# Wider weight rows and larger loads in a streaming encoder step on eight cores

## The chip, the cores and the metric

The kernel runs on all eight cores of one Trainium2 chip. The metric is the time of one execution in microseconds (us), that of the slowest core. Every core reads the whole weight matrix from memory for itself and computes 64 tokens; the cores exchange nothing.

## The reference

One layer of a hybrid encoder in float32, model width 2048, for 256 prompt frames and 64 sample frames. What is computed, cut to what matters:

```
z  = rmsnorm(h) @ w_in                      # 2048 -> q 1024, k 256, v 256, u 1024, g_a 2048, g_b 2048
a  = window_attention(q, k, v) @ w_branch_a # 64-frame chunks, this chunk and the one before
b  = (group_maps(pool_mix(u)) * pool_scale) @ w_branch_b
h += (sigmoid(g_a) * a + sigmoid(g_b) * b) @ w_out
h += square(relu(rmsnorm(h) @ w_up)) @ w_down          # 2048 -> 8192 -> 2048
h += sigmoid(rmsnorm(h) @ w_ple_gate) * rmsnorm(p @ w_ple_proj)
y  = rmsnorm(h)
```

The outputs are y, the last keys and values, and the last inputs of the pooling branch. The weights are 242 MB; each core multiplies them with only 64 tokens (128 for k, v and u, which need the chunk before as well).

## The kernel before, in words

The host lays out the weights as one stream: 128 rows (one for each partition of the on-chip memory), 473,088 float32 columns, in the order in which TensorE needs them (ORDER, line 53). A slot is 1024 columns of all 128 rows, 0.5 MB (0.5243 MB in units of a million bytes); the stream has 462 slots, numbered 0 to 461. Stage by stage they are: P 0 to 3 (the embedding projection), Q0 to 11, KV to 19, Q1 to 27, GA0 to 35, U0 to 43, GA1, GA2, U1, GA3, GB0 to GB2, B, GB3 to 109, the branch products WA and WB to 141, OUT to 173, UP to 301, DOWN to 429, GATE to 461.

In device memory the stream is cut into units (line 757): a unit holds UNIT columns of all 128 rows, row after row, so a row of a unit is contiguous. Before, UNIT is 21,504 columns: 22 units, rows of 84 KB. A load (list LOADS, lines 85 to 89, issued by load(n), lines 294 to 303, all on SyncE's queue) copies a stretch of columns of one unit into the ring `raw`. Before, 142 loads of 3 slots (1.5 MB) take 12 KB out of each 84 KB row; from slot 426 on there are 34 loads of one slot (4 KB a row) and 4 of half a slot (2 KB a row).

The ring holds 27 slots. Load n is issued once TensorE has used every slot whose place it overwrites: `freed(n)` (line 108) turns the load's end less RING into a number of slots, and SyncE waits for the semaphore `used`, which TensorE raises at the end of each slot (line 380). TensorE (from line 316) goes through the slots in order. In products() (line 359) it waits until the load with the slot's columns has landed in full, and multiplies: two matmuls side by side on halves of the array (lines 376, 377), or one of full width for KV and U (line 370). After a slot come the side jobs that JOBS_AFTER hangs on it (side_job, line 382): among them the fold of a finished panel (line 448), which needs the small matrix `pair`. GpSimd makes `pair` (line 462) out of `con`, a table of constants. The first fold stands right behind slot 1, and TensorE works strictly in order.

`con` comes on the other queue, ScalarE's (lines 560 to 567), which issues in this order: the gains (52 KB), the two halves of x (512 KB each, 128 rows of 4 KB), `con` (256 KB, 128 rows of 2 KB), the cached keys and the history. Beside them the weights run on SyncE's queue. Each transfer of 128 rows is spread over 16 DMA engines, 8 rows for each.

The last panels GATE are narrower (GATE_PANELS, line 40), so that little is left behind the last slot: the fold, sigmoid, gating, the last norm and the store of y.

Of the kernel before, what the change touches and what calls it, by code (L numbers as in the profile page):

```python
# [32 lines left out]
PER_PAIR = KA // NPAIR  # L33
QUAD = 4 * T
PANEL = 512
UNIT = 21504
BIG = 3072
SLOT = 1024

GATE_PANELS = ((0, 512), (512, 512), (1024, 512), (1536, 256), (1792, 128), (1920, 128))  # L40
# [3 lines left out]
Y_POOL = (12, 16)  # L44


RING = 27 * SLOT
ACCS = 4
SIDES = 4
ZS = 4  # L50
# [29 lines left out]
COLUMNS = SLOTS * SLOT  # L80
UNITS = COLUMNS // UNIT
assert _at == UNITS * UNIT


LOADS = []
while not LOADS or LOADS[-1][1] < COLUMNS:
    _begin = LOADS[-1][1] if LOADS else 0
    _left = (COLUMNS - _begin) // SLOT
    LOADS.append((_begin, _begin + (BIG if _left > 36 else SLOT if _left > 2 else SLOT // 2)))


WINDOWS = ()
# [3 lines left out]
def load_with(column):  # L96

    return sum(begin <= column for begin, _ in LOADS) - 1
# [9 lines left out]
def freed(n):  # L108

    return -(-(LOADS[n][1] - RING) // SLOT)  # L110

assert all(LOADS[n - LOAD_SEMS][1] <= freed(n) * SLOT for n in range(LOAD_SEMS, len(LOADS)))
assert all(begin // RING == (end - 1) // RING for begin, end in LOADS)

# [73 lines left out]
def encoder_step(nc, x, p_in, gains_in, consts, cache, hist, weights, y, kv_out, pool_out):  # L190
    ctx = ExitStack()
    with ctx:  # L192
        def sb(name, cols, rows=P, on=ctx):
            return on.enter_context(nc.sbuf_tensor(name, [rows, cols], F32))
# [3 lines left out]

        raw = sb("raw", RING)

# [78 lines left out]
        def landing(n):  # L279

            return raw_in[n % LOAD_SEMS], 16 * (n // LOAD_SEMS + 1)
# [11 lines left out]
        def _(sp):  # L293
            def load(n):
                begin, end = LOADS[n]
                u, at = divmod(begin, UNIT)
                if freed(n) > 0:
                    sp.wait_ge(used, freed(n))
                gate = gate_of(n)
                if gate is not None:  # L300
                    sp.wait_ge(*landing(gate))
                nc.sync.dma_start(raw[:, begin % RING:begin % RING + end - begin],
                                  weights[u * P:(u + 1) * P, at:at + end - begin]).then_inc(raw_in[n % LOAD_SEMS], 16)
# [12 lines left out]
        def _(pe):  # L316
            seen = {}

            def need(s, v):
                if seen.get(id(s), 0) < v:  # L320
                    pe.wait_ge(s, v)
                    seen[id(s)] = v

            def stationary(stage, j, k):

                if stage == "P":
                    need(p_loaded, 16)
                    return p_raw[:, k * T:(k + 1) * T]
                if stage in WIDE:
                    need(x_ready[0], 1)  # L330
                    need(x_ready[1], 1)
                    return x_st[:, k * P:(k + 1) * P]
                if stage in ("Q", "GA", "GB"):
                    need(x_ready[0], 1)
                    return x_st[:, k * P + T:(k + 1) * P]
                if stage == "B":
                    need(*taken(("D", k // 4)))
                    st = d_st
                elif stage == "WA":
                    need(*taken(("O", 0)))  # L340
                    st = a_st
                elif stage == "WB":
                    need(*taken(("B", k // 4)))
                    st = b_st
                elif stage == "OUT":
                    need(mixed, k // 4 + 1)
                    st = st_b
                elif stage == "UP":
                    need(h_gain, k // 4 + 1)
                    st = st_a  # L350
                elif stage == "DOWN":
                    need(hid_ready, k // 4 + 1)
                    st = hid
                else:
                    need(h_gain, k // 4 + 5)
                    st = st_b
                return st[:, k * T:(k + 1) * T]

            def products(slot):
                blocks, i, at = BLOCKS[slot], 0, slot * SLOT  # L360
                while i < len(blocks):
# [5 lines left out]
                    need(*landing(load_with(at + (1 + side_by_side) * cols - 1)))  # L367
                    w = raw[:, at % RING:at % RING + cols]
                    if not side_by_side:
# [4 lines left out]
                    first, last = k % depth == 0, k % depth == depth - 2  # L374
                    w2 = raw[:, at % RING + cols:at % RING + 2 * cols]
                    nc.tensor.matmul(acc[n % ACCS][0:T, col:col + cols], stationary(stage, j, k), w, start=first, stop=last)  # L376
# [452 lines left out]
```

## Time and profile before

| | before |
|---|---|
| time, median of 3 runs | 739.87 us (738.5 to 740.21) |
| time of the profiled execution | 739.28 us |
| its span, first to last instruction, slowest core (3) | 737.5 us (the eight cores: 734.5 to 737.5) |
| TensorE busy | 565.7 us, 77% |
| bytes moved by one core | 245.06 MB, mean 332 GB/s |

The profile is of one execution, and the rows below are those of core 3. 1.8 us of the execution's time lie outside its span. Times in the rows are in us from the span's start unless marked ns. PE is TensorE's matmul, PEld its weight load, DVE is VectorE, ACT ScalarE, POOL GpSimd, SP SyncE; SPq and ACTq are queues on which transfers are issued.

### The profile page before, as it was taken

The numbers are of one execution on the slowest core, as the hardware profiler recorded it, in microseconds if no ns is written. First come the engines' busy times: TensorE is split into PE (matmuls) and PEld (weight loads), VectorE is DVE, ScalarE is ACT, GpSimd is POOL, SyncE is SP. The second block draws the span as 40 slices with busy tenths as digits, with TensorE's granted clock in tenths as the row PEclk, the third lists the DMA queues.
The fourth block names the chain that finished last, engine by engine and source line by source line (L and its number), as shares of the span: only waits on it lengthen the run. The fifth ranks groups of instructions, "written<-read, shape, count | busy, mean of one in ns | idle before, by whom it ended". The sixth has DMA issues, their size and how long they took to land.

```text
span 737.5 us, 5595 instructions; the slowest of 8 cores (734.5 to 737.5 us)
## 1 busy us (share of the span) xinstructions
PE 565.7 (77%) x2428; PEld 210.4 (29%) x2428; DVE 66.7 (9%) x155; ACT 71.0 (10%) x136; POOL 10.5 (1%) x15
## 2 busy tenths in 40 slices
PE   1599999999988877677777877676776767667774
PEld 0344444444433322222222322221121211212223
DVE  0420300000010112000000000000010100101114
ACT  1221210011100001000010101000000000000111
POOL 0020000000000000000000000000000000000001
PEclk9998899899998999999998999999899998999997
DMA  8999999999999999999999999999999999999993
GB/s 238 340 336 346 339 340 347 337 340 334 339 346 341 347 343 347 334 344 335 345 345 346 343 339 344 337 342 343 346 343 341 343 331 345 343 348 332 327 327 109
DMA packets 27384, 245.06 MB, mean 332 GB/s; under 512 B 3200, under 2 KB 3712, under 8 KB 9184
## 3 DMA queue, kind: packets, MB, share of 16 engines
q1 hardware_dynamic: 26352, 242.69, 96.6%
q10 hardware_dynamic: 1008, 2.02, 0.9%
q8 instruction: 19, 0.31, 0.2%
q14 instruction: 5, 0.04, 0.0%
HBM read 243.85 MB, written 0.85 MB: 332 GB/s over the span
## 4 chain that ended last, share of the span: by engine, by line
DMA 72%; PE 26%; DVE 1%; ACT 0%; issue 0%; ACTq 0%; DVEq 0%; POOL 0%
DMA raw<-in_weights 69%; PE acc L376 15%; PE acc L370 6%; DMA con<-in_consts 3%; PE side L448 3%; PE side L426 1%; PE side L417 0%; PE acc L377 0%; ACT att L541 0%; PE side L441 0%; PE side L432 0%; DVEq L192 0%; ACT z L506 0%; ACTq L563 0%; DVE att L617 0%
## 5 line engine op out<-in xcount | busy, mean ns | idle before, releaser
L376 PE MATMUL acc<-raw,hid 128*64 128x512 f32 x256 | 129.7, 645 | 59.6 <-DMA raw<-in_weights 59.6
L376 PE MATMUL acc<-raw,st_a 128*64 128x512 f32 x256 | 126.6, 627 | 51.8 <-DMA raw<-in_weights 49.8
L377 PE MATMUL acc<-raw,hid 128*64 128x512 f32 x256 | 129.8, 646 | 0.0
L377 PE MATMUL acc<-raw,st_a 128*64 128x512 f32 x256 | 126.8, 628 | 0.0
L376 PE MATMUL acc<-raw,st_b 128*64 128x512 f32 (+2 forms) x160 | 64.7, 527 | 22.3 <-DMA raw<-in_weights 21.5
L377 PE MATMUL acc<-raw,x_st 128*64 128x512 f32 x160 | 80.5, 647 | 0.0
L376 PE MATMUL acc<-raw,x_st 128*64 128x512 f32 x160 | 80.5, 647 | 0.0
L448 PEld LDWEIGHTS side<-pair,z 128*128 128x128 f32 x416 | 59.2, 218 | 59.7 <-issue 59.4
L376 PEld LDWEIGHTS acc<-raw,hid 128*64 128x64 f32 x256 | 33.2, 143 | 150.9 <-DMA raw<-in_weights 96.5
L448 PE MATMUL side<-pair,z 128*128 128x64 f32 x416 | 66.2, 309 | 11.5 <-POOL pair L462 9.5
L376 PEld LDWEIGHTS acc<-raw,st_a 128*64 128x64 f32 x256 | 32.0, 141 | 129.7 <-DMA raw<-in_weights 64.1
L377 PE MATMUL acc<-raw,st_b 128*64 128x512 f32 (+2 forms) x160 | 64.8, 528 | 0.0
L370 PE MATMUL acc<-raw,x_st 128*128 128x512 f32 x96 | 47.8, 652 | 0.0
L506 ACT ACTIVATE z<-acc,fac 128x512 f32<-128x512 f32 (+2 forms) x32 | 21.1, 660 | 220.2 <-PE acc L377 218.8
L506 ACT ACTIVATE z<-acc 128x512 f32<-128x512 f32 x22 | 13.1, 597 | 269.1 <-PE acc L377 269.1
L376 PEld LDWEIGHTS acc<-raw,st_b 128*64 128x64 f32 x160 | 18.2, 138 | 61.6 <-DMA raw<-in_weights 36.0
L377 PEld LDWEIGHTS acc<-raw,hid 128*64 128x64 f32 x256 | 33.2, 143 | 0.0
L376 PEld LDWEIGHTS acc<-raw,x_st 128*64 128x64 f32 x160 | 21.3, 145 | 40.8 <-issue 39.8
L377 PEld LDWEIGHTS acc<-raw,st_a 128*64 128x64 f32 x256 | 32.0, 141 | 0.0
L370 PEld LDWEIGHTS acc<-raw,x_st 128*128 128x128 f32 x96 | 19.1, 206 | 24.6 <-issue 24.6
L668 DVE TENSOR_TENSOR hid<-act_of 128x256 f32<-128x256 f32 x16 | 6.8, 426 | 184.6 <-ACT act_of L550 184.6
L377 PEld LDWEIGHTS acc<-raw,x_st 128*64 128x64 f32 x160 | 21.3, 145 | 0.0
(109 smaller groups left out, 264.8 us busy)
## 6 DMA issues: line engine op xcount, KB each, us to landing
raw<-in_weights SPq DMA_DIRECT2D x142, 1536.0 KB, 37.6
raw<-in_weights SPq DMA_DIRECT2D x34, 512.0 KB, 19.8
xt<-in_x ACTq DMA_DIRECT2D x2, 512.0 KB, 16.2
raw<-in_weights SPq DMA_DIRECT2D x4, 256.0 KB, 16.7
out_y<-sig SPq DMA_DIRECT2D x2, 192.0 KB, 2.4
con<-in_consts ACTq DMA_DIRECT2D x1, 256.0 KB, 24.6
out_kv_out<-kv ACTq DMA_DIRECT2D x1, 256.0 KB, 10.1
cached<-in_cache ACTq DMA_DIRECT2D x1, 128.0 KB, 27.7
```

The costliest lines, as they stand in the source:

```text
L370: mm = nc.tensor.matmul(acc[n % ACCS][:, :], stationary(stage, j, k), w, start=k == 0, stop=k == depth - 1)
L376: nc.tensor.matmul(acc[n % ACCS][0:T, col:col + cols], stationary(stage, j, k), w, start=first, stop=last)
L377: mm = nc.tensor.matmul(acc[n % ACCS][T:P, col:col + cols], stationary(stage, j, k + 1), w2, start=first, stop=last)
L426: mm = nc.tensor.matmul(out[rows, i * KEYS:(i + 1) * KEYS], q[rows, c * T:(c + 1) * T], kt[rows, p * KEYS:(p + 1) * KEYS], start=True, sto ...
L448: mm = nc.tensor.matmul(out[:, c * T:(c + 1) * T], z_of(n)[:, c * P:(c + 1) * P], pair[:, :], start=True, stop=True)
L506: nc.scalar.activation(z_of(n)[:, 0:cols], acc[n % ACCS][:, 0:cols], ACT.Copy, scale=scale).then_inc(evacuated, 1)
L668: nc.vector.tensor_tensor(quad(hid, j), of, of, ALU.mult).then_inc(hid_ready, 1)
```

## The change

The stream is cut into units of 7 slots: 66 units with rows of 28 KB. A load takes a whole unit, which is one contiguous stretch of 3.5 MB, and the ring has 28 slots, so four such loads. The last two units are taken in pieces of 4, 3, 3, 2, 1 and 1 slots, which start at slots 448, 452, 455, 458, 460 and 461, so there are 64 loads of 7 slots and 6 smaller ones, 70 in place of 180. Order, arithmetic, side jobs and the transfers on ScalarE's queue stay as they are.

```diff
-UNIT = 21504
-BIG = 3072
+UNIT = 7 * 1024
 SLOT = 1024
...
-RING = 27 * SLOT
+RING = 28 * SLOT
...
     _left = (COLUMNS - _begin) // SLOT
-    LOADS.append((_begin, _begin + (BIG if _left > 36 else SLOT if _left > 2 else SLOT // 2)))
+    LOADS.append((_begin, _begin + {14: 4, 10: 3, 7: 3, 4: 2}.get(_left, 1 if _left < 7 else 7) * SLOT))
```

Load 4 (slots 28 to 34) now waits until slots 0 to 6 are used, load 5 until slots up to 13 are, and load n until slots up to 7(n - 3) - 1 are.

## Rows read from the trace of the kernel before

**Rows 1.** The page: the span in 40 slices, and the packets.
```profile
PE   1599999999988877677777877676776767667774
...
GB/s 238 340 336 346 339 340 347 337 340 334 339 346 341 347 343 347 334 344 335 345 345 346 343 339 344 337 342 343 346 343 341 343 331 345 343 348 332 327 327 109
DMA packets 27384, 245.06 MB, mean 332 GB/s; under 512 B 3200, under 2 KB 3712, under 8 KB 9184
```

**Rows 2.** The page: shares of the chain that ended last.
```profile
DMA 72%; PE 26%; DVE 1%; ACT 0%; issue 0%; ACTq 0%; DVEq 0%; POOL 0%
```

**Rows 3.** That chain in order of time: start, length, what.
```profile
2.15 24.61 DMA con<-in_consts
...
422.42 1.08 PE side L448 x8
...
589.21 38.96 DMA raw<-in_weights
...
710.93 16.74 DMA raw<-in_weights
```

**Rows 4.** Busy time by stretch: start:end, length, engines, clock, DMA, GB/s.
```profile
0.00:18.40 18.40, 3.68 (x8) 0.77 (x8) 1.39 (x2) 2.45 (x3) 1.15 (x5) 1.00 0.84 239
18.40:36.90 18.50, 9.61 (x34) 6.07 (x36) 8.29 (x13) 3.92 (x7) 0.32 (x1) 1.00 1.02 340
36.90:55.30 18.40, 18.40 (x59) 7.57 (x60) 4.16 (x11) 4.23 (x7) 4.25 (x2) 0.97 0.99 335
55.30:110.00 54.70, 53.02 (x195) 23.04 (x194) 8.37 (x19) 10.82 (x29) 0.00 (x0) 0.89 1.00 342
...
203.00:664.00 461.00, 337.68 (x1446) 113.61 (x1445) 25.96 (x60) 29.29 (x54) 0.00 (x0) 0.94 1.00 342
...
682.00:700.00 18.00, 13.97 (x62) 4.42 (x64) 2.68 (x9) 2.56 (x4) 0.85 (x1) 1.00 1.00 329
700.00:719.00 19.00, 14.37 (x76) 5.27 (x74) 2.75 (x7) 2.14 (x4) 0.85 (x1) 1.00 0.99 327
```

**Rows 5.** Idle time of PE from 203 to 664 us: total, times, longest.
```profile
PE acc L376 <- DMA raw<-in_weights: 120.1, 84, 2.7
```

**Rows 6.** Transfers by line, KB each, us to landing.
```profile
raw<-in_weights SPq DMA_DIRECT2D x142, 1536.0 KB, 37.6
...
xt<-in_x ACTq DMA_DIRECT2D x2, 512.0 KB, 16.2
...
p_raw<-in_p_in SPq DMA_DIRECT2D x1, 64.0 KB, 2.7
```

**Rows 7.** Start of the timeline: start, length, what [idle before <-releaser].
```profile
14.73 1.23 DVE L694 TENSOR_TENSOR x_st<-xt,gain 128x1024 f32<-128x1024 f32 x1 [13.72 <-DMA xt<-in_x]
...
20.59 1.23 DVE L694 TENSOR_TENSOR x_st<-xt,gain 128x1024 f32<-128x1024 f32 x1 [4.64 <-DMA xt<-in_x]
...
26.82 0.32 POOL L462 TENSOR_TENSOR pair<-con 128x64 f32<-128x64 f32 x1 [25.14 <-DMA con<-in_consts]
...
27.29 1.94 PE L448 MATMUL side<-pair,z 128*128 128x64 f32 x8 [9.51 <-POOL pair L462]
...
43.20 0.82 PE L376 MATMUL acc<-raw,x_st 128*64 128x512 f32 x1
```

**Rows 8.** Timeline, SP alone, from 104 to 105 us.
```profile
104.52 0.33 SPq L302 DMA_DIRECT2D raw<-in_weights  x1
```

**Rows 9.** Timeline of PE around a wait.
```profile
250.35 0.61 PE L376 MATMUL acc<-raw,st_b 128*64 128x512 f32 x1 [2.62 <-DMA raw<-in_weights]
...
252.82 1.12 PE L376 MATMUL acc<-raw,st_b 128*64 128x512 f32 x1
```

**Rows 10.** Busy time by stretch, right behind that wait.
```profile
252.80:256.20 3.40, 3.40 (x11) 1.05 (x12) 1.94 (x4) 0.42 (x1) 0.00 (x0) 0.64 1.02 351
256.20:259.00 2.80, 2.33 (x12) 0.56 (x8) 0.00 (x0) 0.00 (x0) 0.00 (x0) 1.00 1.01 355
```

**Rows 11.** Timeline of PE near the end.
```profile
727.71 0.32 PE L376 MATMUL acc<-raw,st_b 128*64 128x128 f32 x1 [1.01 <-DMA raw<-in_weights]
```

## The prediction

> **What bounds the kernel now.** I read the slices first: from the second on the transfers run at about 340 GB/s to the end, while TensorE is full only up to slice 13 [rows 1]. The chain says the same: 72% transfers [rows 2], mostly waits for weights that follow one another to the last load, whose end TensorE meets at 727.7 [rows 3, 11]. So the time is: when the stream of weights starts, at what rate it runs, where it stands still, and some 10 us of end behind the last landing. Then the start. TensorE is held behind slot 1 until `con` lands: it was issued at 2.15 and took 24.6 us [rows 3], GpSimd starts `pair` at 26.82, TensorE folds at 27.29 [rows 7]. Meanwhile the stream runs ahead into the ring, and TensorE, full from there [rows 4], eats up that lead only by about 200 us. From 203 to 664 it waits 120 us in 84 waits, for weights alone [rows 5]. A profiled 12 KB row is one packet: 142 loads of 128 rows are 18,176 of the 27,384 packets, which is all but 24 of those of 8 KB and more [rows 1, 6].
>
> **Part 1: the other queue at the start (a loss).** The transfers of ScalarE's queue share the 16 engines with the weights. The first half of x is used at 14.73, the second at 20.59, `con` at 26.82 [rows 7]: 5.9 and 6.2 us apart, though `con` has half the bytes of a half of x [rows 6]. At 340 GB/s [rows 4] 5.9 us are 2.0 MB, which is 0.52 MB of x and 1.5 MB of weights, one whole load. So the engines take turns row by row: against 8 rows of ScalarE's queue an engine passes 8 rows of weights, whatever their size. With rows of 28 KB each such turn carries 3.67 MB of weights in place of 1.57, 2.10 MB more, 6.2 us at 340 GB/s. Three turns stand ahead of `con` (the gains land before the weights get going), so it comes 3 x 6.2 = 18.5 us later, at 45. Bounds: at the best slice's 347 GB/s 18.1; at the first slice's 238 26.5 [rows 1]; zero if rows this long are cut on the way. I take 18.5, since the spacing is measured in the middle of it. TensorE's first fold moves from 27.3 to 45.8. Load 0 lands well before that (3.67 MB and 0.5 of x), so it is not what TensorE waits for; the activations and vector work of x, 12 us later by two turns, end before 45 as well.
>
> The Trainium skill ("DMA: Bandwidth & Descriptors", section "Queues, rings and completion order") says that each engine goes round its queues packet by packet. The spacing of 5.9 and 6.2 us for transfers of unequal size agrees; sharing by bytes would have cost the change nothing here, sharing by packets costs 18.5 us.
>
> **Part 2: what the late start costs the stream.** TensorE has nothing to wait for between 27 and about 200 us, so each use of a slot moves by the same 18.5 us, and the ring then fills. Slots 0 to 27 and 1.8 MB of other transfers are 16.5 MB; by the stretches 10.7 MB have moved by 36.9, the rest needs 17.3 us at 335 GB/s: full at 54.2. Load 4 needs slot 6 used: at 44.0 before (the last matmul of it starts at 43.20 and takes 0.82 [rows 7]), now 62.5. The stream stands for 8 us and more. That is not yet the whole loss, as the tightest place comes later, behind the two panels of full width: load 9 (slots 63 to 69) needs slot 41, whose use released a load at 104.52 before [rows 8], now 123.0. Slots 0 to 62 are 33.0 MB, with the others 34.9; 16.85 MB have moved by 55.3, the rest at 342 GB/s takes 52.8 us: at 108.1 the stream of before was that far [rows 4]. A load that finds its queue empty needs time to its first byte: between 1 and 2.7 us, the latter the whole of the 64 KB load of p [rows 6]; I take 1.5. The stream starts slot 63 at 104.5 + 18.5 + 1.5 = 124.5 in place of 108.1: **16.4 us lost**. In general the loss is the delay of `con` less 2.1. Later loads find slots used in time: from there TensorE is given 10.7 us for 7 slots and needs 337.7 / 301 = 1.12 us a slot (301 slots in 461 us), 7.9 us [rows 4]. Three loads always stand behind the one that is awaited, so no dependency stall of a few us starves the stream. At about 200 us TensorE has caught up, and everything to the end is later by what the stream lost.
>
> **Part 3: the rate (a gain).** With rows of 12 KB the stream runs at 342 GB/s over 461 us, with rows of 4 KB at 329 and 327 near the end, the ring still full of outstanding loads at 682 [rows 4]. A slot takes 1.533 and 1.599 us, 0.066 more for 128 rows in place of 43: 0.77 ns of the core's time a row. (By loads the sum is the same, as each has 128 rows.) Rows of 28 KB save 24.4 rows a slot, 0.019 us. From slot 63 to 425 that is 363 x 0.019 = 6.8 us (earlier slots gain nothing, the ring is full). Of the last 36 slots 22 go from 4 KB to 28 KB (0.085 each), 4 to 16 KB, 6 to 12 KB, 2 to 8 KB: 1.9 + 0.3 + 0.4 + 0.1 = 2.7. **9.5 us gained.** Bounds: nothing, if the memory's own rate is the limit, and 21 us if the contiguous 3.5 MB run at the 351 to 355 GB/s that single stretches of 3 us reach [rows 10]. I stay with the row count, since it stands on hundreds of packets at each size.
>
> **Part 4: TensorE in bigger steps, and the end.** A wait for a load grows from 1.4 us (120 / 84) to about 3. After one of 2.62 us [rows 9] TensorE ran a stretch of 3.4 us at a granted clock of 0.64, matmuls of 1.12 against 0.59 us, partly at the lower of its two levels (1.2, not 2.4 GHz), and then at 1.00 [rows 9, 10]. Once a load that costs some 1.7 us, 7.9 + 1.7 = 9.6 of 10.7 us: hidden. Were that cover gone, each load would be late by the difference. At the end it counts. Counted back from the last landing, the pieces are there at -21, -15, -11, -6, -3, -1.6 and 0. At full clock a slot is some 0.86 us (12 matmuls, three slots, in 2.33 [rows 10]) and a fold 1.08 a panel [rows 3], together about 1.0: TensorE is through with slot 457 at -3.2, 459 at about -1, 460 at +0.3 and 461 at +1.3, where before half a slot was left, 0.7 us [rows 11]. At 1.22 us a slot (28.3 us busy in 37 for 23.1 slots [rows 4]) it would be +4.1. **1 us lost**, bounds 0.6 to 3.4. The 9 us behind it stay.
>
> **Sum**, against the profiled execution: 739.3 + 16.4 - 9.5 + 1.0 = 747.2. The median shown is 0.6 above that execution, so 747 stands for either.
>
> **Rivals.**
> A, faster: rows of 28 KB are cut, or the queues share another way for rows this long. `con` stays near 27, the loss of part 2 is zero below a delay of 2.1 us, and 739.3 - 9.5 + 1 = 730.8. It decides the sign from a delay under 10.6 us. For it: nothing in the rows longer than 12 KB shows a turn. Against: at 12 KB the rows were passed whole. 13%.
> B: the row costs nothing at this length; the 0.066 us a slot came from something else near the end. 739.3 + 16.4 + 1 = 756.7, less 2 in the tail. The slice rates wobble between 331 and 348 [rows 1] with equal rows. 17%.
> C: a load that is one contiguous stretch runs better than the count of rows says. At 353 GB/s a slot takes 1.485, 0.048 less for 399 slots, and 2.4 of the old tail: 21.5 gained, 735.2. For it: the stretches above 350; against: nothing before differs in layout, so no row shows it. 15%.
> D: TensorE stays at the lower clock after each wait. 7 slots then need twice 6.0 and 2 of folds, 14 us against 10.7, and 399 / 7 loads times 3.3 add 190 us. Rows 10 speak against it, as the clock rises while it works. 3%, mostly as a few us.
>
> The Trainium skill bears on C too ("HBM Reference"; a core gets "about the 358 GB/s share" with both of a pair streaming). The 342 GB/s here lie below it. At 358 a slot takes 1.465, 0.068 less for 399 slots, and the sum would be 727; no row of this case reaches it for longer than a few us.
>
> **How the numbers follow.** Forecast 52%, A 13%, B 17%, C 15%, D 3%. The forecast's own spread, from the delay of 18.1 to 26.5 and the end, is 744 to 754. For eight in ten I leave A and D out and keep part of B and C: 733 to 757. No change is within 0.2%, 738.4 to 741.4, about what a measurement of this kernel can tell. Slower: the forecast, B, D and the slow edge of C, 72%; same 5%; faster 23%.
>
> **What would show it.** `con` landing 45 us into the span and the first fold behind it (A: 27); three waits of SyncE for TensorE with idle engines, slices three to seven below 340 GB/s and one near 200; load 9 issued at about 123; the steady rate at 346 (B 342, C above 350); 64 waits of some 3 us for TensorE behind 200 us. I am wrong if `con` comes before 37, or if the steady rate passes 350.

## The result, and the profile after

| | before | after |
|---|---|---|
| median | 739.87 us (7 runs, 738.5 to 740.86) | 752.22 us (7 runs, 748.72 to 764.36) |
| after / before | | 1.0136, interval 1.0107 to 1.0165 |
| measured again later (e0, chip of e1 to e3) | 739.66 us (13 runs) | 761.23 us (5 runs), 1.026, interval 1.0219 to 1.03 |

The change makes the kernel slower. The ratios leave out runs in which one half of the chip was disturbed, and as the page of the first profile is of such a run, only its slices, packets and chain are shown, and all further rows of after are of e0, the same kernel again. By the ratio the time is 750 us, in the second measurement 759. The forecast was 747, its range 733 to 757: the first time lies inside it, the second 2 us above it. The page of the first profile after, its slices, packets and chain, in the places of [rows 1, 2]:

```profile
PE   0169999999999878777886788787887798766975
...
DMA  9977987899999999999999999999999999999991
GB/s 237 358 263 221 296 296 260 293 331 330 340 342 346 345 339 347 348 337 348 345 349 338 344 344 341 343 344 346 347 346 345 341 346 342 346 351 338 346 333 53
DMA packets 11543, 245.05 MB, mean 323 GB/s; under 512 B 1440, under 2 KB 1952, under 8 KB 2816
...
DMA 59%; PE 39%; DVE 1%; ACT 0%; issue 0%; ACTq 0%; DVEq 0%; POOL 0%
```

There are 11,543 packets for the same bytes, as the rows are 28 KB. The start has changed: TensorE is full one slice later, and the transfers, which never fell below 327 GB/s between the first and the last slice, run at 221 to 296 from the third slice to the eighth. On core 0 of e0 the dip is shorter: 285, 196 and 325 in the third to the fifth. From about the eleventh slice they are at 345 where 342 stood. The last slice is at 53 where it was 109.

Spans and mean granted clock of the cores of e0 (before: 734.5 to 737.5 us, 0.93 to 0.96):

```profile
core 0: 741.7 us, clock 0.839
core 1: 741.1 us, clock 0.837
core 2: 755.7 us, clock 0.880
core 3: 755.3 us, clock 0.857
core 4: 757.4 us, clock 0.796
core 5: 755.3 us, clock 0.791
core 6: 749.3 us, clock 0.830
core 7: 746.8 us, clock 0.832
```

The cores now spread over 16 us, and the slowest sets the time. Core 0's start beside [rows 7] (start, length, engine, line, what, idle before and its end):

```profile
20.73 1.23 DVE L693 TENSOR_TENSOR x_st<-xt,gain 128x1024 f32<-128x1024 f32 x1 [19.72 <-DMA xt<-in_x]
...
32.27 1.23 DVE L693 TENSOR_TENSOR x_st<-xt,gain 128x1024 f32<-128x1024 f32 x1 [10.32 <-DMA xt<-in_x]
...
43.67 0.32 POOL L461 TENSOR_TENSOR pair<-con 128x64 f32<-128x64 f32 x1 [41.98 <-DMA con<-in_consts]
...
44.13 1.94 PE L447 MATMUL side<-pair,z 128*128 128x64 f32 x8 [20.29 <-POOL pair L461]
```

Both halves of x are 11.5 us apart instead of 5.9, the constants 11.4 behind them: each turn has grown by 5 to 6 us (6.2 was predicted), and `pair` is made at 43.67. On this core it was made at 25.35 before, so 18.3 us later; on core 4 it is 45.17 after 26.60, 18.6 later, and on the eight cores 15 to 19 later. The packets that each queue passed between 7 and 9 us, while the first half of x was on its way (q1 is SyncE's queue with the weights, q10 ScalarE's; number, MB, share of the 16 engines):

```profile
q1 hardware_dynamic: 17, 0.49, 83.1%
q10 hardware_dynamic: 19, 0.08, 13.2%
```

In 2 us 16 engines passed 17 rows of weights and 19 of x, so about one of each per engine: the turns really are of one row. The landings alone, 8 rows against 8, would have looked the same had whole transfers taken turns. Then the stretches of core 0 (start:end, length, busy time of PE, PEld, DVE, ACT, POOL, granted clock, DMA share, GB/s):

```profile
18.40:36.90 18.50, 3.42 (x8) 0.77 (x8) 5.07 (x4) 3.10 (x3) 0.00 (x0) 0.73 1.00 359
36.90:55.30 18.40, 11.17 (x36) 6.24 (x36) 4.68 (x11) 2.34 (x5) 0.32 (x1) 0.50 0.84 292
55.30:110.00 54.70, 53.01 (x210) 23.35 (x209) 12.53 (x30) 13.11 (x32) 4.25 (x2) 0.92 0.86 286
110.00:203.00 93.00, 90.83 (x393) 37.66 (x391) 3.06 (x6) 10.87 (x19) 0.00 (x0) 0.98 1.00 339
203.00:664.00 461.00, 382.24 (x1472) 132.25 (x1472) 26.30 (x61) 30.86 (x57) 0.00 (x0) 0.80 1.00 345
```

The stream stands for a seventh of the stretch from 55 to 110 (share 0.86) and runs at 345 GB/s from 203 on. Core 4 of the same execution:

```profile
55.30:110.00 54.70, 53.60 (x180) 22.12 (x179) 10.45 (x24) 8.84 (x20) 4.24 (x2) 0.76 0.76 254
110.00:203.00 93.00, 93.00 (x316) 37.03 (x314) 4.31 (x11) 12.11 (x26) 0.00 (x0) 0.81 0.88 304
203.00:664.00 461.00, 396.66 (x1542) 141.25 (x1544) 27.16 (x63) 34.20 (x63) 0.00 (x0) 0.79 1.00 345
```

Its clock was 0.76 and 0.81 in the stretches where the ring was full, and from 110 to 203 its stream moved only 304 GB/s. Its steady rate behind that is the same 345. SyncE's timeline shows the issue of load 9 (slots 63 to 69), which needs slot 41, on core 0 and on core 4:

```profile
117.66 0.33 SPq L301 DMA_DIRECT2D raw<-in_weights  x1
...
128.97 0.33 SPq L301 DMA_DIRECT2D raw<-in_weights  x1
```

Core 4 released the slot 11 us later than core 0. The stretch from 55 to 110 us on these two cores before:

```profile
55.30:110.00 54.70, 53.01 (x219) 23.10 (x219) 9.48 (x21) 11.13 (x29) 0.00 (x0) 0.97 1.00 338
...
55.30:110.00 54.70, 53.01 (x208) 23.22 (x206) 9.06 (x20) 11.13 (x29) 0.00 (x0) 0.96 1.00 339
```

and the load that the use of slot 41 released then:

```profile
99.32 0.33 SPq L302 DMA_DIRECT2D raw<-in_weights  x1
...
102.33 0.33 SPq L302 DMA_DIRECT2D raw<-in_weights  x1
```

The clocks were alike there, 0.97 and 0.96, the transfers never stood, and the two cores were 3 us apart.

### The profile page after: what moved, and what is told of

Read it like the earlier page. It is cut to its first block, busy times and chain, and to the rows that moved or that the text cites. A ratio compares the mean times of both kernels' runs of the same rounds, so it can differ in the third digit from the quotient of the medians.

```text
span 759.8 us, 5468 instructions; the slowest of 8 cores (739.8 to 759.8 us)
## 1 busy us (share of the span) xinstructions
PE 606.0 (80%) x2428; PEld 227.4 (30%) x2428; DVE 66.8 (9%) x155; ACT 71.0 (9%) x136; POOL 10.5 (1%) x15
## 2 busy tenths in 40 slices
DMA packets 11543, 245.05 MB, mean 323 GB/s; under 512 B 1440, under 2 KB 1952, under 8 KB 2816
## 4 chain that ended last, share of the span: by engine, by line
DMA 59%; PE 39%; DVE 1%; ACT 0%; issue 0%; ACTq 0%; DVEq 0%; POOL 0%
DMA raw<-in_weights 54%; PE acc L375 25%; PE acc L369 7%; DMA con<-in_consts 5%; PE side L447 5%; PE side L425 1%; PE acc L376 0%; PE side L416 0%; ACT att L540 0%; PE side L440 0%; PE side L431 0%; DVEq L191 0%; ACTq L562 0%; DVE att L616 0%; DVE mx L622 0%
## 5 line engine op out<-in xcount | busy, mean ns | idle before, releaser
L375 PE MATMUL acc<-raw,hid 128*64 128x512 f32 x256 | 147.6, 738 | 43.5 <-DMA raw<-in_weights 43.5
L375 PE MATMUL acc<-raw,st_a 128*64 128x512 f32 x256 | 139.6, 695 | 43.1 <-DMA raw<-in_weights 43.1
L376 PE MATMUL acc<-raw,hid 128*64 128x512 f32 x256 | 147.6, 738 | 0.0
L376 PE MATMUL acc<-raw,st_a 128*64 128x512 f32 x256 | 139.7, 695 | 0.0
L376 PE MATMUL acc<-raw,x_st 128*64 128x512 f32 x160 | 91.7, 724 | 0.0
L375 PE MATMUL acc<-raw,x_st 128*64 128x512 f32 x160 | 91.7, 724 | 0.0
L375 PEld LDWEIGHTS acc<-raw,hid 128*64 128x64 f32 x256 | 40.2, 165 | 145.4 <-issue 84.2
L375 PEld LDWEIGHTS acc<-raw,st_a 128*64 128x64 f32 x256 | 36.8, 155 | 127.2 <-issue 76.2
L375 PE MATMUL acc<-raw,st_b 128*64 128x512 f32 (+2 forms) x160 | 62.9, 540 | 14.4 <-DMA raw<-in_weights 14.4
L376 PE MATMUL acc<-raw,st_b 128*64 128x512 f32 (+2 forms) x160 | 62.9, 541 | 0.0
L369 PE MATMUL acc<-raw,x_st 128*128 128x512 f32 x96 | 51.2, 691 | 0.0
L376 PEld LDWEIGHTS acc<-raw,hid 128*64 128x64 f32 x256 | 40.3, 165 | 0.0
L375 PEld LDWEIGHTS acc<-raw,x_st 128*64 128x64 f32 x160 | 23.4, 158 | 48.4 <-issue 47.4
L376 PEld LDWEIGHTS acc<-raw,st_a 128*64 128x64 f32 x256 | 36.8, 155 | 0.0
L375 PEld LDWEIGHTS acc<-raw,st_b 128*64 128x64 f32 x160 | 21.0, 144 | 49.4 <-issue 28.9
L375 PE MATMUL acc<-raw,p_raw 128*64 128x512 f32 x8 | 7.6, 1082 | 20.3 <-DMA raw<-in_weights 20.3
L376 PEld LDWEIGHTS acc<-raw,x_st 128*64 128x64 f32 x160 | 23.4, 159 | 0.0
```

The costliest lines, as they stand in the source:

```text
L369: mm = nc.tensor.matmul(acc[n % ACCS][:, :], stationary(stage, j, k), w, start=k == 0, stop=k == depth - 1)
L376: mm = nc.tensor.matmul(acc[n % ACCS][T:P, col:col + cols], stationary(stage, j, k + 1), w2, start=first, stop=last)
```

## The experiments

Each kernel is the changed one with the edit shown, unless said otherwise. Ratios are to the kernel before, run beside it.

**e0, the change again.** 

> The changed kernel again, for an undisturbed profile and a second ratio on the chip of the runs beside it. Theory (late start): ratio about 1.0136 as measured; the constants land near 42 to 45 us, load 9 is issued at 115 to 123 us, the slices from the third to the eighth show the stream standing, then 345 GB/s. Rival (TensorE's clock and its bigger steps make the loss): the stream would be behind by less than 5 us at slot 63, and the loss would grow between 200 and 700 us, with TensorE behind the landings there.

Measured: 761.23 us, ratio 1.026. Load 9 was issued at 117.7 on core 0 and 129.0 on core 4; on four cores it lies between 115 and 118, on the other four between 125 and 129, later than expected. The rates are those above. The mechanism of the theory holds, its ratio does not: the late start costs more on cores with a low clock between 55 and 203 us. Part of the rival's second half holds too: TensorE ends late behind the stream on several cores (part 4 below).

**e1, short rows at the start.**

```diff
-    LOADS.append((_begin, _begin + {14: 4, 10: 3, 7: 3, 4: 2}.get(_left, 1 if _left < 7 else 7) * SLOT))
+    _size = 1 if _begin < 21 * SLOT else {14: 4, 10: 3, 7: 3, 4: 2}.get(_left, 1 if _left < 7 else 7)
+    LOADS.append((_begin, _begin + _size * SLOT))
```

> The changed kernel, but with the first 21 slots in loads of one slot (rows of 4 KB of the 28 KB), all else as changed. Theory (turns row by row at the start): three turns pass 1.57 MB in place of 11 MB of weights, the constants land at 12 to 17 us, TensorE's first fold moves there, the stream never stands, and only the gain in rate and the coarser end are left: 739.9 - 9.5 + 2.5 = 733 us, ratio 0.990. Rival (bigger steps of TensorE and its clock): they are unchanged from slot 21 on, so the time stays within 3 us of 750, ratio 1.010 or more.

Measured: 737.13 us, ratio 0.9971 (0.9957 to 0.9984), all cores within 732.2 to 734.8 us. The constants took 13.5 us on core 1 (chain of waits: start, length, what):

```profile
2.15 13.51 DMA con<-in_consts
```

Undoing only the start turns the loss into a gain, so the start is the loss. It is 4 to 5 us short of the 733 expected, which pointed at the end (f2) and at the rate.

**e2, the same loads out of rows of 84 KB.**

```diff
-UNIT = 7 * 1024
+UNIT = 21 * 1024
```

> The changed kernel with the same loads, ring and rows of 28 KB a load, but laid out in units of 21 slots, so that each load takes 28 KB out of rows of 84 KB, as the layout before had them. Theory (only the length of the row read counts): same time as the change, ratio within 0.3% of 1.0136, steady rate 345 GB/s. Rival (the contiguous 3.5 MB give the rate): the steady rate falls back to 342 GB/s or below, 4 to 8 us more than the change.

Measured: 754.25 us, ratio 1.0209 (1.0151 to 1.0267). The steady stretch of core 0:

```profile
203.00:664.00 461.00, 367.47 (x1464) 128.13 (x1460) 26.31 (x61) 31.55 (x58) 0.00 (x0) 0.83 1.00 343
```

343 against 345 GB/s, but the time lies between the two measurements of the changed kernel: with a start that depends on the cores' clocks, 3 us can't be told from the time. Inconclusive on the time; g3 repeats it without that start.

**e3, the constants ahead of x.** On ScalarE's queue:

```diff
+            nc.scalar.dma_start(con[:, :], consts).then_inc(con_in, 16)
             for i in range(2):
...
-            nc.scalar.dma_start(con[:, :], consts).then_inc(con_in, 16)
```

> The changed kernel with the constants issued ahead of the two halves of x on ScalarE's queue, nothing else. Theory (turns row by row): the constants land after one turn instead of three, at 18 to 22 us, x after two and three, at 33 and 45 us; TensorE folds at once, but is held at slot 8 by the sums over x (1.9 + 5.4 us behind the second half) until about 52 us, where it was at 45.7 before: a delay of 7 us in place of 16 to 18, so the loss of the stream falls from about 15 to about 5 us: 740 us, ratio 1.000. Rival (clock and steps): within 2 us of the change, ratio above 1.010.

Measured: 749.1 us, ratio 1.013 (1.0064 to 1.0196): a miss. Core 0:

```profile
17.87 0.32 POOL L461 TENSOR_TENSOR pair<-con 128x64 f32<-128x64 f32 x1 [16.19 <-DMA con<-in_consts]
...
42.27 1.22 DVE L693 TENSOR_TENSOR x_st<-xt,gain 128x1024 f32<-128x1024 f32 x1 [9.62 <-DMA xt<-in_x]
...
55.86 0.61 PE L395 MATMUL side<-ones,sums 128*128 128x1 f32 x4
```

The landings are as expected, one turn, two and three. The norm's sums reach TensorE at 55.9 and not 52, on other cores at up to 60, and slot 41 was used at 111 to 115 where 99 to 105 stood before: 8 to 13 us late, 10 in the mean, in place of 7. From 18 to 55 us TensorE ran at a mean granted clock of 0.63 to 0.65 on five cores, the slowest among them, and at 1.00 on three; as one of these three used slot 41 last of all, the late sums carry most of the miss. Moving a transfer ahead of others only chooses which of them is late; all of them had work behind them.

**f1, the start alone, in the kernel before.**

```diff
-    LOADS.append((_begin, _begin + (BIG if _left > 36 else SLOT if _left > 2 else SLOT // 2)))
+    LOADS.append((_begin, _begin + (7 * SLOT if _begin < 21 * SLOT else BIG if _left > 36 else SLOT if _left > 2 else SLOT // 2)))
```

> The kernel before, with its layout, ring of 27 slots, loads of 3 slots and fine end, but with the first 21 slots in three loads of 7 (rows of 28 KB out of 84 KB): the start of the change alone. Theory (turns row by row make the constants late, and the stream then waits for TensorE): constants at 42 to 45 us, slot 41 used at 115 to 124 us. The load of slots 66 to 68 needs it; the old stream reached slot 66 at 112.7, 6.7 us of slack with the time to the first byte, so 9 to 12 us are lost, 750 us, ratio 1.013. As loads of 3 slots are released sooner, this is some 4 us less than the start costs in the changed kernel. Rival (the loss comes from the coarse ring and the coarse end): within 2 us of before.

Measured: 756.66 us, ratio 1.0242 (1.0196 to 1.0287). Three loads alone, in the old layout with the old ring and end, cost 18 us, 6 more than the theory gave. Spans and clocks of three cores:

```profile
core 5: 744.4 us, clock 0.908
core 6: 754.7 us, clock 0.875
core 7: 754.5 us, clock 0.892
```

Six cores took 739.7 to 744.4 us, 5 to 10 more than the 734.8 that a core takes in the kernel before on this chip; two took 754.6. The slowest core from 55 to 110 us:

```profile
55.30:110.00 54.70, 53.60 (x192) 22.31 (x191) 12.54 (x30) 10.76 (x29) 4.25 (x2) 0.81 0.86 273
```

At a clock of 0.81 TensorE freed the ring more slowly; the six faster cores had 0.90 to 1.00 there. So the price of a late start is the delay less the slack, and then whatever the slowest core adds.

**f2, short rows at the start and a fine end.** To e1 this adds

```diff
+    _size = (1 if _begin < 21 * SLOT else {21: 4, 17: 3, 14: 3, 11: 2, 9: 2, 7: 2, 5: 2, 3: 1}.get(_left, 0.5 if _left < 3 else 7))
+    LOADS.append((_begin, _begin + int(_size * SLOT)))
```

> The changed kernel with the first 21 slots in loads of one slot (as in e1) and the last 21 in pieces of 4, 3, 3, 2, 2, 2, 2, 1 and four halves. In e1 TensorE ended 2.2 to 4.5 us behind the last byte of weights, before 1.1 to 1.6. Theory (the coarse end costs 1.5 to 3 us beyond what smaller rows cost): TensorE ends 1.5 to 2 us behind the last byte, 2 us less than e1: 735 us, ratio 0.993 to 0.995. Rival (TensorE is behind at the end because of its clock, whatever the pieces): same as e1, 0.997.

Measured: 733.7 us, ratio 0.9938 (0.9918 to 0.9957), 2.4 us better than e1 by the ratios. Its slices:

```profile
GB/s 236 340 351 344 336 337 345 345 344 342 343 345 345 346 342 349 344 348 344 345 344 351 342 343 347 344 348 346 341 343 343 354 338 348 341 348 344 337 336 51
```

and core 1 in the steady stretch:

```profile
203.00:664.00 461.00, 353.10 (x1450) 123.26 (x1448) 25.92 (x60) 29.67 (x55) 0.00 (x0) 0.87 1.00 345
```

No slice between the first and the last falls below 336 GB/s. This version beats both kernels. It also has four cores with the low clock at the place where the changed kernel lost its time. Core 4 from 55 to 203 us:

```profile
55.30:110.00 54.70, 53.60 (x192) 22.27 (x192) 9.05 (x20) 11.12 (x29) 0.00 (x0) 0.79 1.00 341
110.00:203.00 93.00, 93.00 (x363) 37.81 (x359) 1.96 (x4) 9.97 (x18) 0.00 (x0) 0.81 1.00 342
```

Its transfers never stood, and cores 4 to 7, all at 0.79 to 0.81 there, took 729.0 to 730.0 us, no longer than cores 0 to 3 with 730.4 to 733.8 and a clock of 1.00 from 55 to 110. So the low clock alone costs nothing here; it costs when the start is late.

**f3 and f4, rows of 4 KB, in loads of one slot and of seven.** In f3 every load is one slot out of rows of 28 KB; in f4 the units are of one slot, contiguous, and a load takes 7 of them:

```diff
-UNIT = 7 * 1024
+UNIT = 1024
...
-                u, at = divmod(begin, UNIT)
+                u, k = begin // UNIT, (end - begin) // UNIT
...
-                                  weights[u * P:(u + 1) * P, at:at + end - begin]).then_inc(raw_in[n % LOAD_SEMS], 16)
+                                  weights[u * P:(u + k) * P, :].rearrange("(u p) c -> p u c", p=P)).then_inc(raw_in[n % LOAD_SEMS], 16)
```

> The changed layout (units of 7 slots) and ring with every load one slot, so 128 rows of 4 KB out of rows of 28 KB, for the steady rate alone. Theory (0.77 ns of a core's time a row or a load's share): 328 GB/s from 203 to 664 us. Rival (the 4 KB stretch of before was slow for another reason, such as the end of the stream): 340 GB/s or more.

> The changed kernel with the stream laid out in units of one slot (contiguous 0.5 MB, rows of 4 KB) and each load of 7 slots taking 7 such units, so 896 rows of 4 KB in one load of 3.5 MB, for the steady rate and the start. Theory by rows: 328 GB/s; by loads: 345 GB/s as the change. Theory of turns by row: the constants land after 24 rows of 4 KB an engine, at 13 to 17 us, although the loads are of 3.5 MB; if the turns went by whole loads, they would land at 42 us.

Measured: 761.47 and 761.92 us, one run each, so only the rates and the landings are read. Core 0 of f3 in the steady stretch:

```profile
203.00:664.00 461.00, 340.87 (x1404) 89.91 (x1404) 25.95 (x60) 29.88 (x55) 0.00 (x0) 0.99 1.00 331
```

and of f4, with its packets:

```profile
203.00:664.00 461.00, 375.21 (x1432) 129.21 (x1428) 26.31 (x61) 30.52 (x56) 0.00 (x0) 0.80 1.00 333
```

```profile
DMA packets 61719, 245.05 MB, mean 323 GB/s; under 512 B 1440, under 2 KB 1952, under 8 KB 61696
```

331 and 333 GB/s: the length of the row carries most of it and the size of the load little, as 3.5 MB in one load gains 2 GB/s over 0.5 MB, and 28 KB in a row 12 more. The constants of f4, whose first loads are of 3.5 MB in rows of 4 KB, are at hand at 18.6 us on core 0 (timeline of GpSimd), at 20.2 on core 4:

```profile
18.60 0.32 POOL L461 TENSOR_TENSOR pair<-con 128x64 f32<-128x64 f32 x1 [16.92 <-DMA con<-in_consts]
```

They did not wait for whole loads, but they are 1 to 4 us later than the 13 to 17 expected. The packets of core 0 from 9 to 18 us:

```profile
q1 hardware_dynamic: 428, 1.75, 61.8%
q10 hardware_dynamic: 418, 1.11, 39.0%
```

Here too the turns go by the row. From 5 to 9 us the weights had passed 164 rows against 76; why the first turns were not even is not shown.

**g1, rows of 12 and 16 KB at the start.**

```diff
+    _size = (3 if _begin // SLOT % 7 == 0 else 4) if _begin < 21 * SLOT else {14: 4, 10: 3, 7: 3, 4: 2}.get(_left, 1 if _left < 7 else 7)
```

> The changed kernel with the first 21 slots in loads of 3 and 4 slots (rows of 12 and 16 KB), all else as changed. So far the constants landed at 13 to 15 us behind rows of 4 KB and at 41 to 44 behind rows of 28 KB. Theory (turns row by row): two turns with rows of 12 KB and one of 16, so 1.5 us more than the kernel before: constants at 27 to 29 us. The stream has 2.1 us of slack there by the sum, so it stands for at most a few us, more on a core whose clock is at 0.81: ratio 0.997 to 1.001. Rival (any long load at the start holds it, whatever the row): 1.010 or more.

Measured: 741.31 us, ratio 1.0009 (0.9992 to 1.0026), as expected. The constants took 24 to 28 us on the eight cores, on core 0:

```profile
2.16 25.92 DMA con<-in_consts
```

With e1 and the change itself this is a series: rows of 4, 12 to 16 and 28 KB, constants after 13.5 to 15, 24 to 28 and 40 to 44 us, ratios 0.997, 1.001 and 1.014 to 1.026.

**g2, f2 with loads of 3 and 4 slots between.**

```diff
+    ... 0.5 if _left < 3 else 3 if _begin // SLOT % 7 == 0 else 4))
```

> As f2 (first 21 slots in loads of one slot, fine end), but all loads between of 3 and 4 slots (rows of 12 and 16 KB), in the layout of 7 slots. The mean granted clock fell from 0.94 with loads of 3 slots to 0.82 to 0.90 with loads of 7. Theory (the clock follows the length of TensorE's waits, and it costs only at the end and where the stream has no slack): clock back at 0.92 or more, steady rate 343 to 344 against 345 (1.5 us lost), TensorE ends 1.5 us behind the last byte on every core (up to 4 us gained on the worst): 733 to 735 us, the same as f2 within 0.3%. Rival (the lower clock costs throughout): 3 us or more faster than f2.

Measured: 739.18 us, ratio 0.9974 (0.9959 to 0.999), slower than f2 by 0.4%, and the clock stayed at 0.88 to 0.92. Both theories miss: smaller steps did not bring the clock back to 0.94, and nothing was gained by them. The steady rate was 343, and the last weights came 4 to 7 us later than in f2. Some 2.4 of that lie between the two chips (the kernel before took 740.84 us beside g2 and 738.47 beside f2), and 343 against 345 GB/s makes 2.7 us in 461, so the two together nearly account for it: g2 lost by its rate, with rows of 12 and 16 KB that are not one stretch, and not by the clock.

**g3 and g4, f2 with rows of 84 KB, and f2 again.** g3 is f2 with UNIT = 21 * 1024, so that its loads of 7 slots are not contiguous.

> As f2, with the same loads and ring, but laid out in units of 21 slots (rows of 84 KB), so that a load of 7 slots is no longer one contiguous stretch. In e2 the steady rate was 343 GB/s with that pitch against 345, but the start blurred the times. Theory (contiguity of the load adds 0.5% to the rate): 3 to 4 us slower than f2, ratio 0.998 to 0.999. Rival (only the length of the row counts): 0.994 as f2.

> f2 again, on the chip and beside the runs of the one with the long pitch: ratio 0.992 to 0.996, steady rate 345 GB/s.

Measured on one chip: g3 736.85 us, 0.9979 (0.9964 to 0.9994); g4 734.06 us, 0.9943 (0.9922 to 0.9963). The steady stretch of core 0 of g3:

```profile
203.00:664.00 461.00, 359.15 (x1462) 124.75 (x1460) 25.88 (x60) 29.91 (x55) 0.00 (x0) 0.87 1.00 344
```

and of g4:

```profile
203.00:664.00 461.00, 372.50 (x1460) 128.81 (x1456) 25.84 (x60) 29.90 (x55) 0.00 (x0) 0.83 1.00 345
```

Contiguous loads are worth 0.36%, 2.7 us, and 1 to 2 of 345 GB/s. The theory holds; the two intervals only just meet, at 0.9964 and 0.9963, but the last packet of weights says the same: it comes at 719.6 to 723.3 us in g3 and at 716.3 to 719.5 in g4.

## Why the forecast was right in sign and size, and where its steps missed

**Part 1, the turns: right.** Predicted 18.5 us for the delay of `con`; measured 18.3 and 18.6 on two cores, 15 to 19 on all eight. Equal numbers of rows passed on both queues, in e0 and in f4, and f4 shows that the size of the load is no part of it. The Trainium skill ("DMA: Bandwidth & Descriptors", section "Queues, rings and completion order") has each engine alternate between its queues by the packet, and puts a packet at typically 9 to 17 descriptors. The alternation is what these traces show; its unit here was one row, at 4, 12 and 28 KB alike, and the measurement decides. Rival A, rows cut on the way, is out: the page after has 8,727 packets of 8 KB and more, of which 64 loads of 128 rows are 8,192, so a row of 28 KB is one packet.

**Part 2, the loss of the stream: too small for the cores that set the time.** The sum said 16.4 us, by a slot 41 that moves only by the delay of `con`. On core 0 it moved so: load 9 went out at 117.66 after 99.32, 18.3 later; with 1.5 us to the first byte (0.9 to 2.2 in the traces of loads 4 and 9) that is 119.2 against the old stream's 108.1, 11.1 lost, as this core used its slots 5 us earlier than core 3, whose rows the sum took. On core 3 itself load 9 went out at 125.2 after 104.52, so 18.6 were lost. On core 4 it went out at 128.97 after 102.33, 26.6 later, and by the same count 22.4 us were lost. The step that failed is "TensorE has nothing to wait for between 27 and about 200 us, so each use of a slot moves by the same 18.5 us": the clock granted between 55 and 110 us was 0.76 on core 4 in this execution, and 0.96 before. The next step failed there with it, "Later loads find slots used in time": loads 9 to 13 went out at 129.0, 141.4, 150.1, 161.9 and 174.7, 11.4 us apart where the stream needs 10.7, at a clock of 0.81. By its packets of weights the stream of core 4 was 26 us behind the one of before at slot 140, that of core 0 12.

Before the change such a stretch was free, since the ring was far from full; core 3's own was at 0.89 [rows 4] with the stream at 342 GB/s, and f2 shows four cores at 0.79 to 0.81 with the transfers at full share. Afterwards each us of it is paid, and the kernel takes the worst of eight cores. The wide spread of the times fits that; f1 shows it without the rest of the change. What makes the chip grant one core 0.8 and another 1.0 at this point is not shown by these runs.

**Part 3, the rate: right in GB/s, by two causes and not one, and worth less.** Predicted 346 GB/s, measured 345 on every core shown, and 331 to 333 for rows of 4 KB (predicted 328). But the sum put all of it down to the number of rows and nothing to contiguity. The same rows out of 84 KB gave 343 to 344, so the row count brought 1 to 2 of the 4 GB/s forecast and the contiguous load 1 to 2 more; that the two nearly add up to the forecast is luck. Rival B is out, and C came true only in part: contiguity is worth 2.7 us of the 21.5 it was given. By the packets of weights the stream of e0 gained 3.4 us from slot 84 to 425 and 3.8 on the last 37 slots (means of eight cores), 7 in place of 9.5; the long stretch was to bring 6.8, the end 2.7. What remains of it in the time is the 4 to 5 us of f2 and g4. f2 ends its stream some 7 us earlier than before by the last packet of weights (717.6 to 719.2 against 724.3 to 726.8, of which 1.4 may lie between the chips), and loses part of that behind it, since TensorE still ends 1.5 to 6 us after that packet, before 1.1 to 1.6.

**Part 4, the end: right at full clock, mis-sized on the other cores.** 1 us was taken, with bounds of 0.6 to 3.4. In e0 the last wait for weights in the chain of core 0 is (start, length, what)

```profile
693.55 33.67 DMA raw<-in_weights
```

so TensorE was its own bound from 727.2 and used the last slot at 732.3, 5.1 us later; in core 4

```profile
709.87 30.50 DMA raw<-in_weights
```

from 740.4 to 748.0, 7.6 us. Before it was 0.7, from 727.67 to 728.4 [rows 3, 11]. Not all of this is loss, as the last bytes came while it worked: from the last packet of weights to TensorE's last matmul it took 2.9 to 7.5 us in e0, 1.1 to 1.6 before. Core by core the end cost 1.3 to 6 us. The sum had priced TensorE there at full clock. Cores 0, 1 and 4 had 1.00 from 712 to 725 us and took 2.9 to 3.0, so they lost 1.3 to 1.8, near the forecast; cores 3, 5, 6 and 7 had 0.73 to 0.82 and took 4.7 to 7.5. Core 6 from 715 to 725 us:

```profile
715.00:725.00 10.00, 10.00 (x40) 3.67 (x40) 2.10 (x5) 1.07 (x2) 0.85 (x1) 0.76 0.99 343
```

g1 shows the same split in one execution: 7.3 and 7.5 us on the two cores at 0.81, 3.0 to 4.0 on the six at 1.00. The slowest core of e0, core 4, is one of those at 1.00, so the end is no large part of its time. The finer end of f2 and g4 took 1.6 to 2.8 us where the clock was 0.85 or more, against 2.9 to 4.5 in e1, and still 4.5 and 6.0 on two cores at 0.81.

The waits between grew as predicted in kind: 38 for weights on core 0, 2.1 us on average and 4.5 at most, where core 3 had 84 of 1.4 and 2.7 at most before [rows 5]. The waits of TensorE on core 0 from 203 to 664 us (total, times, longest):

```profile
PE acc L375 <- DMA raw<-in_weights: 78.6, 38, 4.5
```

They cost nothing before the end, as the steady rate of 345 on cores at a clock of 0.79 and 0.80 shows; rival D, TensorE as the bound throughout, is out.

**The sum.** 747.2 against 750 by the ratio in the first measurement and 759 in the second. The size is in part luck: the start cost more than its term on the cores that set the time, and less on core 0. With the terms as the traces of e0 and of before have them, by packets of weights at slot 140 and at the end of the stream, on core 0: 12.4 lost at the start, 8.5 gained after it, 1.3 lost at the end, some 5 us in all, and its span is 741.7 after 736.3. On core 4, the slowest: 26.3 lost, 7.4 gained, 1.4 lost at the end, 20.3 in all, and its span is 757.4 after 736.9.

## What to carry to other kernels

Two queues share the DMA engines by turns of one row each: in front of a small transfer that something waits for, the rows of the big stream want to be short, and can be long as soon as it has landed. Longer rows and a contiguous load then give their percent for nothing (here 0.6% with a fine end). Before a ring or a start is made tighter, look for the place with the least slack between the use of a slot and the moment the stream needs it, and price it with the slowest clock of any core, as that is the one that counts once the slack is gone. With slack left the same low clock cost nothing (f2).

## What was not expected of the hardware

With 27 or 28 slots in the ring, the steady rate rose with the length of the row from 331 (4 KB) by 342 (12 KB) to 343 to 344 (28 KB out of 84) and 345 GB/s (28 KB contiguous). The mean granted clock of TensorE fell from 0.93 to 0.96 to 0.79 to 0.92 in every version whose steady loads were of 7 slots or of 3 and 4 (g2), and stayed at 0.95 to 0.99 in f3 with loads of one slot. Why g2 did not come back to 0.94 is open. Between 18.4 and 36.9 us, with both queues at work, the rows of 28 KB of e0 ran at 359 to 367 GB/s on the eight cores, above the steady 345 (a packet is counted where it starts; spread over its length core 0 has 357).
